# Gate bias and residual moved from VectorE into TensorE's accumulations in a hybrid encoder layer on eight cores

## The diff under test

- Gate bias: `b_gate` is loaded once, as six rows of 512, to partitions 0 to 5 and again to 32 to 37 (`bias_in`), and split in a high and a low float32r part (`bias_pair`). `pick[:, gate, :]` is a 128 x 128 matrix of zeros with ones in the two rows of that gate half. The first matmul of each gate group is `pick` by `bias_pair`, 512 columns, and starts the accumulation. ScalarE's sigmoid reads the logits in PSUM. The six loads, spreads and adds (L623) go, and so does the buffer `logit`.
- Residual: `skip` goes, with its loads, spreads and two operations. `alpha_pair` holds ALPHA on the diagonal in two float32r parts. Before the first piece of w_out in each bank TensorE adds ALPHA * h by three matmuls of 128 columns for each of the eight tiles (`skip_rows`). The statistics and the first normalising operation read PSUM; L714 goes.
- Last norm: `ln_g` and `ln_b` are broadcast to 128 partitions by DMA, issued by SyncE after the last piece. Two zero fills on GpSimd and the two spreads go.

The diff, cut to its core:

```diff
 # SyncE
-                if n == 1:
-                    sp.wait_ge(zeroed, 3)
-                    for dst, src in ((gain0, ln0_g), (bias0, ln0_b)):
-                        load_row(sp, dst, src, ln0_loaded)
-                if n == PIECE_BRANCH - 1:
-                    sp.wait_ge(zeroed, 6)
-                    load_bias(0)
-                    load_bias(1)
-                i = (n - BIAS_AFTER) // 3
-                if i >= 2 and n == BIAS_AFTER + 3 * i:
-                    wait_read(sp, GROUP_BRANCH + 2 * (i - 2))
-                    load_bias(i)
-                if n == PIECE_OUT:
-                    sp.wait_ge(zeroed, 8)
-                    for dst, src in ((gain1, ln_g), (bias1, ln_b)):
-                        load_row(sp, dst, src, ln_loaded)
+            sp.wait_ge(o_done, 1)
+            for dst, src in ((gain1, ln_g), (bias1, ln_b)):
+                sp.dma_start(dst[:], src.partition_broadcast(P)).then_inc(ln_loaded, 16)
 # GpSimd
-            for buffer in (gain0, bias0, v_own, v_halo, bias_g):
+            for buffer in (v_own, v_halo):
                 g.memset(buffer[:], 0.0).then_inc(zeroed, 1)
+            g.memset(bias_pair[:].bitcast(F32), 0.0).then_inc(zeroed, 1)
+            g.memset(pick_in[:], 0.0).then_inc(zeroed, 1)
+            for first_row in (BIAS_HI, BIAS_LO):
+                g.affine_select(out=pick_in[:], in_=pick_in[:], compare_op=ALU.not_equal, fill=1.0, base=-first_row,
+                                pattern=[[-1, N_GATES], [0, P]], channel_multiplier=1).then_inc(pick_built, 1)
-            for row in (gain1, bias1):
-                g.memset(row[:], 0.0).then_inc(zeroed, 1)
 # ScalarE
+            for first_row in (BIAS_HI, BIAS_LO):
+                act.dma_start(bias_in[first_row:first_row + N_GATES, :],
+                              b_gate.rearrange("o (r c) -> (o r) c", c=HALF)).then_inc(bias_g_loaded, 16)
+            act.wait_ge(ident_ready, 1)
+            s.activation(alpha_pair[:, 0, :], ident[:], ACT.Copy, scale=ALPHA).then_inc(alpha_hi_ready, 1)
             act.wait_ge(var_ready, 1)
...
             s.activation(h_hi[:], hT[:, :, HALO:KEYS], ACT.Copy).then_inc(h_hi_ready, 1)
+            act.wait_ge(pick_built, 2)
+            s.activation(pick[:], pick_in[:], ACT.Copy).then_inc(pick_ready, 1)
+            act.wait_ge(bias_g_loaded, 32)
+            act.wait_ge(zeroed, 4)
+            for first_row in (BIAS_HI, BIAS_LO):
+                s.activation(bias_pair[first_row:first_row + N_GATES, :], bias_in[first_row:first_row + N_GATES, :],
+                             ACT.Copy).then_inc(bias_hi_ready, 1)
...
-                    act.wait_ge(gated, gate_half(b, h) + 1)
-                    s.activation(sig[:, h, :], logit[:, h, :], ACT.Sigmoid).then_inc(sig_ready, 1)
+                    act.wait_ge(pieces_done, n)
+                    if b == 1:
+                        wait_read(act, group - 3)
+                    elif b == 2:
+                        act.wait_ge(summed[h], 1)
+                    s.activation(sig[:, h, :], PS[:, bank(group), :], ACT.Sigmoid).then_inc(bank_read[bank(group)], 1)
 # VectorE
+            dve.wait_ge(alpha_hi_ready, 1)
+            v.scalar_tensor_tensor(alpha_pair[:, 1, :], ident[:], ALPHA, alpha_pair[:, 0, :].bitcast(F32), ALU.mult,
+                                   ALU.subtract).then_inc(alpha_lo_ready, 1)
-            dve.wait_ge(ln0_loaded, 32)
-            dve.wait_ge(x_turned, KC // 2)
-            for row in (gain0, bias0):
-                then(v.stream_shuffle(row[:], row[:], [0] * QUADRANT))
-            then(v.scalar_tensor_tensor(skip[:], x_sb[:], ALPHA, gain0[:], ALU.mult, ALU.mult))
-            v.scalar_tensor_tensor(skip[:], bias0[:], ALPHA, skip[:], ALU.mult, ALU.add).then_inc(skip_ready, 1)
+            dve.wait_ge(bias_hi_ready, 2)
+            v.tensor_tensor(bias_pair[lo_rows, :], bias_in[lo_rows, :], bias_pair[lo_rows, :].bitcast(F32),
+                            ALU.subtract).then_inc(bias_lo_ready, 1)
...
-                    dve.wait_ge(sig_ready, gate_half(b, h) + 1)
+                    wait_read(dve, group - 1)
...
-                    v.tensor_tensor(logit[:, h, :], PS[:, bank(group), :], bias_g[:, h, :], ALU.add)\
-                        .then_inc(bank_read[bank(group)], 1)
-                    wait_read(dve, group)
-                    dve.nop().then_inc(gated, 1)
...
-                if n in (37, 38):
-                    dve.wait_ge(ln_loaded, 32)
-                    spread((gain1, bias1)[n - 37][:])
-                    dve.wait_ge(bias_g_loaded[r // 3], 16 * (b + 1))
-                    spread(bias_g[:, r // 3, :])
...
-                v.tensor_tensor(res[:, a:z], PS[:, bank(GROUP_OUT + i), 0:z - a], skip[:, a:z], ALU.add)\
-                    .then_inc(res_part, 1)
                 for c in range(a, z, 256):
-                    then(v.bn_stats(stats2[:, c // 256, :], res[:, c:c + 256]))
+                    then(v.bn_stats(stats2[:, c // 256, :], PS[:, bank(GROUP_OUT + i), c - a:c - a + 256]))
 # TensorE
+                if gate is not None:
+                    pe.wait_ge(pick_ready, 1)
+                    pe.wait_ge(bias_lo_ready, 1)
+                    mm(PS[:, bank(group), :], pick[:, gate, :], bias_pair[:], start=True, stop=False)
...
+            def skip_rows(part):
+                first, end = OUT_PARTS[part]
+                start_group(GROUP_OUT + part)
+                for c in range(first, end, P):
+                    h_pair = (h_hi[:, c // P, :], h_lo[:, c // P, :])
+                    for p, (x, a) in enumerate(((0, 0), (1, 0), (0, 1))):
+                        mm(PS[:, bank(GROUP_OUT + part), c - first:c - first + P], h_pair[x], alpha_pair[:, a, :],
+                           start=c == first and p == 0, stop=False)
...
+                if kh == 0:
+                    pe.wait_ge(alpha_lo_ready, 1)
+                    for part in ((0,), (1, 2))[h]:
+                        skip_rows(part)
                 pe.wait_ge(m_lo_ready, kh + 1)
```

More of the change, by code:

```diff
@@ L126, in hybrid_layer @@
         xh_sb = sb("xh_sb", [P, D])
-        merged, skip = xh_sb, x_sb
+        merged = xh_sb
+        alpha_pair = sb("alpha_pair", [P, 2, P], F32R)
         stats = sb("stats", [P, 2, 2, 6])
@@ L192, in hybrid_layer @@
         raw_loaded = [sem(f"raw_loaded{s}") for s in range(RAW_SLOTS)]
-        bias_g_loaded = [sem(f"bias_g_loaded{s}") for s in range(2)]
+        bias_g_loaded = sem("bias_g_loaded")
+        pick_built = sem("pick_built")
+        pick_ready = sem("pick_ready")
+        bias_hi_ready = sem("bias_hi_ready")
+        bias_lo_ready = sem("bias_lo_ready")
         ln_loaded = sem("ln_loaded")
@@ L728, in centre @@
             def centre(part):
-                cols = slice(*OUT_PARTS[part])
-                return step(v.scalar_tensor_tensor(res[:, cols], res[:, cols], mv2[:, 0:1], gain1[:, cols],
-                                                   ALU.subtract, ALU.mult))
+                first, end = OUT_PARTS[part]
+                return step(v.scalar_tensor_tensor(res[:, first:end], PS[:, bank(GROUP_OUT + part), 0:end - first],
+                                                   mv2[:, 0:1], gain1[:, first:end], ALU.subtract, ALU.mult))
+            dve.wait_ge(ln_loaded, 32)
             centred_0 = centre(0)
@@ L779, in plain_piece, with split_piece @@
                 last.then_inc(pieces_done, 1)
-            def split_piece(n, group, x_hi, x_lo, first, end):
+            def split_piece(n, group, x_hi, x_lo, first, end, gate=None):
                 i = n - N_PLAIN
@@ L786, in split_piece @@
                     start_group(group)
+                if gate is not None:
+                    pe.wait_ge(pick_ready, 1)
+                    pe.wait_ge(bias_lo_ready, 1)
+                    mm(PS[:, bank(group), :], pick[:, gate, :], bias_pair[:], start=True, stop=False)
                 pe.wait_ge(w_hi_ready, i + 1)
                 for k in range(K_PIECE):
-                    mm(PS[:, bank(group), :], x_hi[:, k, :], w_view[0][:, k, :], start=first and k == 0, stop=False)
+                    mm(PS[:, bank(group), :], x_hi[:, k, :], w_view[0][:, k, :],
+                       start=first and gate is None and k == 0, stop=False)
                     mm(PS[:, bank(group), :], x_lo[:, k, :], w_view[0][:, k, :], start=False, stop=False)
@@ L814, in out_piece @@
                             ins = mm(PS[:, bank(group), 0:z - a], x, w_view[w][:, k, a:z],
-                                     start=kh == 0 and k == 0 and p == 0, stop=kh == 1 and k == K_PIECE - 1 and p == 2)
+                                     start=False, stop=kh == 1 and k == K_PIECE - 1 and p == 2)
                     if kh == 1:
@@ L819, in out_piece, with column_pieces @@
                     ins.then_inc(pieces_done, 1)
-            def column_pieces(n, first_piece, group):
+            def column_pieces(n, first_piece, group, gate=None):
                 k0 = K_PIECE * (n - first_piece)
```

(3 more changed lines are left out.)

65 lines of the change are left out of this document (21 added, 44 removed).

## The program it belongs to

```python
h = _layer_norm(concat([meta, x]), ln0_g, ln0_b)
proj = h @ w_in
(a_b, a_c, a_h, a_z, q, k, v, b_z, c_u, c_z, g_logit) = split(proj)
y_a = a_b * causal_depthwise_conv(a_c * a_h, conv_w) * silu(a_z)
y_b = sliding_sink_attention(q, k, v, sinks) * silu(b_z)
y_c = multiscale_pool(c_u, pool_w, pool_scale) * silu(c_z)
gates = sigmoid(g_logit + b_gate)                 # 3 gates of 1024 columns
merged = gates[0] * (y_a @ w_br_a) + gates[1] * (y_b @ w_br_b) + gates[2] * (y_c @ w_br_c)
out = merged @ w_out
return _layer_norm(ALPHA * h + out, ln_g, ln_b)   # ALPHA = 2 ** 0.25
```

## The kernel as it stood

| what | us |
|---|---|
| median of 3 runs | 171.3 |
| the three runs | 167.68, 171.30, 171.88 |
| the profiled execution, its own time | 167.43 |
| its span on the slowest core (core 6) | 165.6 |
| spans of the eight cores | 162.2 to 165.6 |
| TensorE busy on core 6 | 144.4 (87%) |
| VectorE busy | 130.9 (79%) |
| ScalarE busy | 88.1 (53%) |

### Its profile

How to read it: one execution, slowest core, us unless ns; L and a number is a source line. 1 busy time by engine, 2 the same in 40 slices (tenths; PEclk the granted TensorE clock), 3 DMA queues, 4 the chain that set the end, 5 groups by cost and what they waited for, 6 DMA issues and landing times.

```text
span 165.6 us, 2032 instructions; the slowest of 8 cores (162.2 to 165.6 us)
## 1 busy us (share of the span) xinstructions
PE 144.4 (87%) x764; PEld 121.5 (73%) x764; DVE 130.9 (79%) x182; ACT 88.1 (53%) x90; POOL 11.6 (7%) x24
## 2 busy tenths in 40 slices
PE   6929999999999999899899999389999918999910
PEld 6929999999888788687678788136888807779910
DVE  0475940532999969997699999999899999789793
ACT  3036000054777888399993784925678374374000
POOL 8000175000000000000000000004000000000000
PEclk9996999999999999999999999968999995699985
DMA  4999999999999999999989589999898792000003
GB/s 117 224 288 332 338 328 350 316 347 340 354 334 326 342 355 339 346 303 352 328 289 297 229 271 283 309 358 291 254 314 285 243 321 123 0 2 4 0 0 127
DMA packets 6953, 42.90 MB, mean 259 GB/s; under 512 B 936, under 2 KB 1320, under 8 KB 1952
## 3 DMA queue, kind: packets, MB, share of 16 engines
q1 hardware_dynamic: 6560, 42.30, 77.9%
q10 hardware_dynamic: 384, 0.48, 1.2%
HBM read 42.25 MB, written 0.52 MB: 258 GB/s over the span
## 4 chain that ended last, share of the span: by engine, by line
PE 34%; DVE 22%; DMA 19%; ACT 15%; issue 8%; DVEq 0%; SPq 0%; ACTq 0%
DMA raw<-w_stream 14%; DVE w_lo L559 11%; ACT w_hi L399 9%; PE PS L777 8%; PE PS L789 5%; PE PS L794 5%; PE PS L790 5%; PE PS L814 5%; DMA x_sb<-x_own 5%; PE PS L897 3%; ACT probs L454 2%; ACT L404 2%; DVE xh_sb L609 1%; DVE probs L650 1%; DVE sig L606 1%
## 5 line engine op out<-in xcount | busy, mean ns | idle before, releaser
L559 DVE TENSOR_TENSOR w_lo<-raw,w_hi 128x1024 fp32r<-128x1024 f32 x64 | 75.0, 1219 | 12.5 <-ACT w_hi L399 11.4
L399 ACT ACTIVATE w_hi<-raw 128x2048 fp32r<-128x2048 f32 x32 | 60.6, 1909 | 23.3 <-DMA raw<-w_stream 14.8
L789 PE MATMUL PS<-w_hi,h_hi 128*128 128x512 f32 x88 | 37.0, 420 | 0.0
L790 PE MATMUL PS<-w_hi,h_lo 128*128 128x512 f32 x88 | 35.7, 405 | 0.0
L794 PE MATMUL PS<-w_lo,h_hi 128*128 128x512 f32 x88 | 24.9, 405 | 0.0
L777 PE MATMUL PS<-hT,raw 128*128 128x130 f32 (+1 forms) x192 | 24.0, 290 | 0.0
L777 PEld LDWEIGHTS PS<-hT,raw 128*128 128x128 f32 x192 | 23.9, 201 | 0.0
L789 PEld LDWEIGHTS PS<-w_hi,h_hi 128*128 128x128 f32 x88 | 17.1, 195 | 4.1 <-issue 0.5
L794 PEld LDWEIGHTS PS<-w_lo,h_hi 128*128 128x128 f32 x88 | 17.1, 195 | 4.1
L790 PEld LDWEIGHTS PS<-w_hi,h_lo 128*128 128x128 f32 x88 | 17.1, 195 | 3.9 <-issue 0.2
L484 ACT ACTIVATE sig<-logit 128x512 f32<-128x512 f32 x6 | 3.8, 628 | 13.3 <-DVEq L626 13.3
(11 more groups left out here) (145 smaller groups left out, 167.6 us busy)
## 6 DMA issues: line engine op xcount, KB each, us to landing
raw<-w_stream SPq DMA_DIRECT2D x38, 1024.0 KB, 8.6
kv_piece<-w_stream SPq DMA_DIRECT2D x1, 1024.0 KB, 11.4
x_sb<-x_own SPq DMA_DIRECT2D x2, 256.0 KB, 6.4
xh_sb<-x_halo ACTq DMA_DIRECT2D x1, 320.0 KB, 5.0
pool_wt<-pool_w SPq DMA_DIRECT2D x1, 256.0 KB, 10.9
out<-res SPq DMA_DIRECT2D x1, 256.0 KB, 2.1
out<-res ACTq DMA_DIRECT2D x1, 128.0 KB, 2.2
out<-res SPq DMA_DIRECT2D x1, 128.0 KB, 2.2
```

The source lines that it names most:

```text
L399: s.activation(w_hi[:, i % SPLIT_SLOTS, :], raw[:, raw_slot(n), :], ACT.Copy).then_inc(w_hi_ready, 1)
L559: v.tensor_tensor(w_lo[:, i % SPLIT_SLOTS, part], raw[:, raw_slot(n), part], w_hi[:, i % SPLIT_SLOTS, part].bitcast(F32), ALU.subtract).th ...
L789: mm(PS[:, bank(group), :], x_hi[:, k, :], w_view[0][:, k, :], start=first and k == 0, stop=False)
L790: mm(PS[:, bank(group), :], x_lo[:, k, :], w_view[0][:, k, :], start=False, stop=False)
```

## Expected

Up to 83 us stream and attention set the pace, then VectorE's queue or, at 0.81, nearly TensorE. Core 3: 164.0, waits -3.5, bias +1.5, residual +6.0, tail -0.5 give 167.5; plus 1.8 is 169.3 us, range 160.5 to 174.0.

## On the chip

Run time went down by 5.1%.

| | before | after |
|---|---|---|
| median of the runs side by side | 169.49 us | 159.34 us |
| the four runs | 167.47, 167.68, 171.30, 171.88 | 158.31, 159.05, 159.64, 173.19 |
| the profiled execution's own time | 167.43 | 159.05 |
| its span, slowest core | 165.6 (core 6) | 157.2 (core 0) |
| VectorE busy on that core | 130.9 | 114.6 |

The ratio is 0.9491 (0.9462 to 0.952), 5.1% faster. It compares the three executions of 158.31 to 159.64 us with the two of 167.47 and 167.68, and leaves out the slower ones, such as that of 173.19 us, in which cores 6 and 7 ran at a granted clock of 0.82.

The account below looks back on a forecast made before the run.

Parts of the forecast that it names:

- the pair of cores at 0.81: Cores 2 and 3, nearly TensorE-bound in the branches, would end last at 167.5 us, or 164.5 with cheap residual matmuls.
- core 6's sum: End of a core at full clock, from 165.6 us: down 5.6 to 160.0, or down 8.3 to 157.3.
- A: Rival: no core held at 0.81, or only late; 161.8 us, or 159 with cheap residual matmuls; chance 0.31.
- the low price of the residual: 24 residual matmuls at 0.11 us each, 2.6 us at full clock, 3.0 at 0.81; 166.3 us with held cores.
- The residual's price: 24 uncovered 128-column matmuls behind the last branch piece, taken at 0.22 us each: 5.3 us, or 6.0 at 0.81.
- The bias off VectorE: Six spreads and six adds leave VectorE's branch queue, 8.5 us; core 6's TensorE waits fall by 7.7, 0.5 left.
- The half clock's own share: On core 6, full clock behind the long waits: L897's stretch -1.9 us, first turn and the piece behind it -2.7.
- The bias onto TensorE: Six 512-column matmuls in the gate groups, 0.23 us each: 1.4 us on core 6, 1.5 on core 2.
- Setup, last norm: Early copies and the last norm's broadcast rows cost nothing; under 2 us if setup's cover went; broadcasts land in 3.1 us.
- The tail: At the end the last residual add leaves the chain, 0.46 us, counted as -0.5; statistics read PSUM at unchanged cost.
- rival C: The weight stream becomes the bound, 2 to 4 us on top of 161.8: 164 to 166; chance 0.05 with others.
- Rival B: The 0.81 clock comes earlier and to more cores, 4.3 us on top of the forecast: 173.6 us; chance 0.20.

Follow-up runs that it names:

- experiment 2: Changed kernel with its gate bias back on VectorE (six loads, spreads and adds), residual still by matmul; 169.81 us, ratio 1.0123 to the kernel before.
- experiment 8: The changed kernel again, no edit, on another chip; 160.07 us once, five times 173.65 to 175.32 us.
- experiment 10: The changed kernel again, no edit, on a third chip; 174.69 us, ratio 1.0089 to the kernel before.
- 12: The kernel before with its six gate bias spreads left out, on a fourth chip; 170.96 us beside 172.85.
- 9: Changed kernel with its residual back on VectorE, run once more on a third chip; 172.4 us, ratio 0.9918 to the kernel before.
- 11: The kernel before with its six gate bias spreads left out and nothing in their place, on a third chip; 171.07 us, ratio 0.9872.
- experiment 1: Changed kernel with its residual back on VectorE, bias by matmul and last norm by DMA kept; 157.39 us, ratio 0.9365 to the kernel before.
- experiment 3: Changed kernel with the residual's matmuls issued twice, 48 in place of 24; ratio 0.962 to the kernel before.
- experiment 4: The kernel before with 14 and 16 overwritten matmuls filling TensorE's waits at L897 and the first turn of `merged`; ratio 0.9887.
- experiment 5: Changed kernel with residual back on VectorE, plus six stream shuffles on VectorE where the bias spreads stood; 162.32 us, ratio 0.9654 to the kernel before.
- experiment 6: The kernel before with its six bias rows broadcast to 128 partitions by DMA, spreads gone, adds left; 167.9 us, ratio 0.9893.
- experiment 7: Changed kernel with the last norm's rows spread on VectorE as before; 160.06 us beside 160.07 for the changed kernel on the same chip.

## Review

### Why the prediction was wrong, point by point

- **Which core sets the end: the step that failed.** The forecast took the pair of cores at 0.81 from the profile of before over into the profile after, and gave "no core held" 0.31. The clock is no property of a core or of this kernel: it held cores 2 and 3 from 86.6 us in one profile, 0 and 1 in experiment 2, 4 and 5 in experiment 8, 6 and 7 in experiment 10, four in 12, all eight in 9 and 11, and none in the first profile of the changed kernel and those of experiments 1 and 3 to 7. With none held, core 6's sum holds, as the text had said under A. The mechanism for a late-held pair was sound: where it was met, in an execution of experiment 7, the pair ended at 165.2 and 165.4 us and set the time at 167.17. The sum had 164.5 and 166.3 with the low price of the residual, 167.5 and 169.3 with the one that the forecast took.
- **The residual's price: mis-sized twofold.** Taken at 0.22 us a matmul from L865, which has the same width but is plain float32 in two passes; measured 0.11 (2.6 us for 24), as the 256-column float32r rows have it. The type decided, not the width. The two choices together make up 169.3 against 159.05: 7.5 us from the kind of core (169.3 to 161.8), 2.7 from the price.
- **The range left out half of A.** A had two ends, 161.8 and 159 us, and the prediction kept both prices for the range; its lower bound of 160.5 lets only the dear one in.
- **The bias off VectorE: as forecast for core 6.** The three waits went from 7.74 us to 0.41, against 0.5 forecast, and the half clock with them. Experiments 1, 2 and 5 show the bias as the cause. The half clock's own share (4.6 us by rows) was right for the stretches, but experiment 4 gave only 1.9 of it back alone: the terms hold only together.
- **The bias onto TensorE: as forecast by rows.** Six matmuls of 512 columns, without a wait. On core 0 the matmuls behind two of them start 0.23 and 0.24 us later (117.68 to 117.91, 126.23 to 126.47), the 0.23 of the sum.
- **Setup, last norm: nothing, as said.** Nothing was lost or gained up to 104 us, and experiment 7 moved 0.0 us. ScalarE got a second table load of 1.28 us that the prediction didn't list; it lay ahead of the norm's root, where ScalarE waits 3.89 us for VectorE. The two broadcasts landed 10.1 and 11.2 us after their issue and not 3.1, still far ahead of the centring.
- **The tail: right in sign.** The statistics from PSUM took 432 ns beside 428 from SBUF, so the add's 0.46 us went at no price.
- **The stream (rival C): right as a danger, not as the bound.** The DMA share from 104 to 133 is 0.99 and ScalarE still waits for pieces, but core 0 has only 0.41 us of TensorE's wait there. Experiment 6 shows how little was missing: 1.5 MB more took most of the gain back.
- **Rival B: its time right by luck, its rule open.** 173.6 us worked out, 173.19 to 175.33 measured in the changed kernel (experiment 7 included) with a pair or more held from early on. Two errors cancel in it: it carries the residual at 3.0 us too much, and it adds 4.3 us for the early onset where the executions of 167.17 (late) and 173.65 us (from about 17 us on) lie 6.5 apart. The Trainium skill ("TensorE: Matmul & The Clock Gate", section "Seeing it yourself") puts the limit on a whole die, once three of its cores run dense. The level agrees with the traces (0.81), the extent does not: in experiments 8 and 10 it was one pair of neighbours, with the other two cores of that die at 0.978 to 0.990 under the same work. Whether the change makes it more frequent can't be told: the chips differ far more than the kernels (one of four executions in the first comparison, two of five in experiment 1, none of experiment 3's four, five of six in experiment 8, where the kernel before had it from early on in five of seven).

Core 6's sum with the low price gave an end at 157.3 us, and core 0 ended at 157.2. That it fits to 0.1 us is partly chance: the eight ends spread from 154.4 to 157.2 (core 6 at 156.0). From the place where the wait ahead of the attention's matmuls began (104.94 us before, 105.59 after) to the end, core 6 took 60.7 us before and core 0 took 51.6, which is 9.1 us less against the sum's 8.3; core 0 came there 0.65 us later.

### What to carry to other kernels

Work that stands in the queue of the second-busiest engine is worth its full time where the busiest one waits for it, and more where the wait also drops that one's clock; moving it onto the busiest engine pays only where it costs little there. Here the bias paid (8.5 us of VectorE for 1.4 of TensorE), the residual did not (0.5 for 2.6). Each part of a mixed change should be tried alone: without the residual's move the kernel is 1.3% faster still. And what is moved onto the busiest engine costs most where that engine has no wait left to give back: on the chip where cores were held in every execution, the whole change made the kernel 0.9% slower. Before a forecast rests on a core's clock in one profile, look whether it comes back in another execution; price a matmul by a row of its type before one of its width; and where a rival has two prices, let the range hold both.

### What the runs showed of the hardware

- Two neighbouring cores were held together at a granted clock of 0.82 to 0.83 while the others kept 0.96 to 0.99 (experiments 8, 10), in other profiles four or all eight (12, 9). The changed kernel takes 173 to 175 us when that begins early, 167 in an execution with a mean clock of 0.88, and 159 without. Onsets were seen at about 17, 74 and 86.6 us. How often it comes depended on the chip.
- A 128-column float32r matmul with new weights starts every 0.11 us, like one of 256 columns; at 0.81 every 0.13 (148.25, 148.38 on core 4 of experiment 8). The Trainium skill ("TensorE: Matmul & The Clock Gate", section "LDWEIGHTS (loading the stationary operand)") has a load take its columns divided by 1.2 in ns, which makes 107 ns for 128 as an estimate. The distance between two starts agrees with that; the record of one load is longer, 0.19 us, and overlaps the next.
- After TensorE's wait of 3.44 us and that of 4.03 us the granted clock was half; with matmuls in the gaps it was not, at the same start of the work behind them (experiment 4). After waits of 1.9 to 2.1 us it fell to half on some cores (core 1 in experiment 2, five in experiment 5) and not on others (core 2 in the earlier trace rows, three in experiment 5).
- Reading PSUM in place of SBUF cost VectorE's statistics 4 ns on 428.
